# A two-layer hybrid decoder trunk: the first layer's attention interleaved with its input projection, and the turned mix split straight from PSUM

## The diff under test

- The input projection takes its slabs in the order 3, 4, 2, 0, 1, so that the window attention's columns come first. Slab 4 is the narrow one (272 columns).
- PE's program interleaves: the heads' transposes and the first window's scores go between quarters of the fourth slab, the first window's probabilities and values, the second window's scores and GLA's transposes between quarters of the fifth. Behind the fifth remain GLA's scores, its key-value products and states, its outputs and the second window's values. DVE, ACT and GpSimd are reordered to match.
- Window attention's turned queries and keys, probabilities and turned probabilities lie in the first two ring slots; the loads of the feed-forward's first two slabs wait for the mix to be turned.
- GpSimd multiplies the GLA's output gate by the norm's gain as soon as the gate is there. ACT sums the squares of GLA's outputs with its accumulator, one activation for each head, in place of an activation for each tile and a reduction on DVE. DVE applies the norm and the gate in one operation for each head and tile, in place of a DVE multiplication and two GpSimd ones.
- In both layers ACT rounds the turned mix from PSUM, and DVE subtracts from PSUM; the copy to SBUF is gone.
- `keep_busy` before the output projection of layer 0 goes from 13 matmuls to 6.

The diff, cut to its core:

```diff
-L0_ORDER = (2, 0, 3, 4, 1)
+L0_ORDER = (3, 4, 2, 0, 1)
...
+                if n in (L0_FFN, L0_FFN + 1):
+                    sp.wait_ge(mixT_done, 4)
...
+        VALUE_BANK = [1, 3, 6, 6, 6, 6]
+        SCORE_BANKS = [(4, 5), (0, 1, 4, 5), (0, 1, 2, 3), (0, 1, 2, 3), (2, 3), (2, 3)]
...
+        first_spare = ring[:, place(L0_PROJ), :]
+        first_spare2 = ring[:, place(L0_PROJ + 1), :]
+        probs = tuple(v.rearrange("p (h k) -> p h k", h=8) for v in (first_spare[:, 2048:4096], first_spare2[:, 0:2048]))
         probs += tuple(spare[:, 2048 * i:2048 * (i + 1)].rearrange("p (h k) -> p h k", h=8) for i in (0, 1, 0, 1))
-        probsT = [ws[:, c:c + 2048].rearrange("p (k h t) -> p k h t", k=2, h=8) for c in (2048, 2048, 0, 0, 0, 0)]
+        probsT = [v.rearrange("p (k h t) -> p k h t", k=2, h=8)
+                  for v in 2 * [first_spare2[:, 2048:4096]] + 4 * [ws[:, 0:2048]]]
+        qk_at = (first_spare[:, 0:2048], qkT)
...
-                keep_busy(ps[7], 6)
                 turn_mix(0, 1)
-                keep_busy(ps[7], 7)
+                keep_busy(ps[2], 6)
...
+            project0(0)
+            project0(1)
+            project0(2)
+            project0(3, (0,))
+            pe.wait_ge(proj_out, 6)
+            for tt in range(TT):
+                last = nc.tensor.transpose(ps[7][0:16, tt * P:(tt + 1) * P], pr[:, tt, GLOW:GLOW + 16], ident)
+            last.then_inc(gT_done, 1)
             pe.wait_ge(head_rows_ready, 1)
-            turn_q(SQ, ps[2:4])
+            turn_q(SQ, ps[4:6])
             pe.wait_ge(dup_ready, 1)
-            turn_k(ps[4:5])
-            pe.wait_ge(lin_scores_ready, 2)
+            turn_k(ps[6:7])
+            project0(3, (1,))
+            pe.wait_ge(gT_ready, 1)
+            pe.wait_ge(late_in, 64)
+            for tt in range(TT):
+                last = mm(ps[7][:, tt * 256:(tt + 1) * 256], gT[:, tt * P:(tt + 1) * P], gup[:, :],
+                          start=True, stop=True)
+            last.then_inc(z_done, 1)
             pe.wait_ge(head_T_ready, 3)
             pe.wait_ge(masks_ready, 3)
             scores(0)
...
+            project0(3, (2, 3))
+            pe.wait_ge(la_ready, 1)
+            for tt in range(TT):
+                mm(ps[6][:, tt * 256:(tt + 1) * 256], tri, la[:, tt, :], start=True, stop=True)
+                mm(ps[7][:, tt * 256:(tt + 1) * 256], same, la[:, tt, :], start=True, stop=True)
+                for hp in range(2):
+                    c = 4 * hp + 2 * tt
+                    last = mm(ps[0][:, c:c + 2], la[:, tt, hp * P:(hp + 1) * P], con[:, C_CH:C_CH + 2],
+                              start=True, stop=True)
+            last.then_inc(cum_done, 1)
+            pe.wait_ge(proj_out, 8)
+            project0(4, (0,))
+            turn_probs(0)
+            project0(4, (1,))
+            weigh_values(0)
+            project0(4, (2,))
+            pe.wait_ge(decay_ready, 1)
+            pe.wait_ge(pv_used, 1)
+            scores(1)
+            pe.wait_ge(gla_ops_ready, 1)
+            for src, bank in ((qin, ps[6]), (kin, ps[7])):
+                for hp in range(2):
+                    for tt in range(TT):
+                        c = (2 * hp + tt) * P
+                        last = nc.tensor.transpose(bank[:, c:c + P], src[:, tt, hp * P:(hp + 1) * P], ident)
+                last.then_inc(gla_T_done, 1)
+            project0(4, (3,))
+            pe.wait_ge(gla_T_ready, 2)
+            for tt in range(TT):
+                linear_scores(0, ps[6:8], tt, tt, tt)
+            pe.wait_ge(lin_scores_ready, 2)
+            pe.wait_ge(proj_out, 10)
+            for c in range(3):
+                r = 64 * (c % 2)
+                for hp in range(2):
+                    last = mm(ps[KV_BANK[c]][:, hp * 256:(hp + 1) * 256], kst[r:r + 64, c // 2, hp * P:(hp + 1) * P],
+                              pr[r:r + 64, c // 2, GV + hp * 256:GV + (hp + 1) * 256], start=True, stop=True)
+            last.then_inc(kv_done, 1)
+            turn_probs(1)
             pe.wait_ge(state_ready, 1)
             linqT = linT[0][0]
             for tt in range(TT):
@@ -984,15 +1000,8 @@
                             last = mm(o, linqT[:, hh // 2, c * 64:(c + 1) * 64], state[:, c - 1, hh, :],
                                       start=False, stop=True)
                 last.then_inc(lin_out_done, 1)
...
-            pe.wait_ge(probs_ready, 1)
-            scores(1)
-            turn_probs(0)
-            pe.wait_ge(lin_used, 2)
-            weigh_values(0)
-            turn_probs(1)
+            weigh_values(1)
             turn_mix(0, 0)
-            pe.wait_ge(pv_used, 1)
-            weigh_values(1)
             out_projection0()
...
+            def upper_mix(layer, tt):
+                for b in range(2):
+                    act.wait_ge(mixT_done, 4 * layer + 2 * tt + b + 1)
+                    A(xhi[:, 4 * b:4 * b + 4, tt * P:(tt + 1) * P], ps[4 * tt + b][:, :].rearrange("p (c t) -> p c t", c=4),
+                      ACT.Copy).then_inc(xhi_ready, 1)
...
+            act.wait_ge(proj_out, 4)
+            head_squares(SQ, 10)
             upper_parts(IN0_Q + 12, 4)
             copy0(2)
+            act.wait_ge(head_rows_ready, 1)
+            for d in range(2):
+                ins = A(dup[:, :, 0:2, d, :], pr[:, :, SK:SK + 128].rearrange("p t (g c) -> p t g c", g=2), ACT.Copy)
+            ins.then_inc(dup_ready, 1)
+            upper_parts(IN0_Q + 16, 1)
+            copy_turned(0, [(4, 0), (5, 512), (6, 1024)])
+            upper_parts(IN0_Q + 17, 1)
+            act.wait_ge(proj_out, 6)
+            for tt in range(TT):
+                A(pr[:, tt, GOUT:GOUT + 512], pr[:, tt, GOUT:GOUT + 512], ACT.Silu).then_inc(silu_ready, 1)
             act.wait_ge(z_ready, 1)
             step(A(tmp[:, :, :], eb[:, :, :], ACT.Exp, scale=-1.0))
             settle()
             A(tmp[:, :, :], tmp[:, :, :], ACT.Ln, bias=1.0).then_inc(softplus_ready, 1)
-            act.wait_ge(proj_out, 6)
-            for tt in range(TT):
-                A(pr[:, tt, GOUT:GOUT + 512], pr[:, tt, GOUT:GOUT + 512], ACT.Silu).then_inc(silu_ready, 1)
-            upper_parts(IN0_Q + 16, 4)
+            exps(0)
+            upper_parts(IN0_Q + 18, 2)
             copy0(3)
             act.wait_ge(cum_done, 1)
             act.wait_ge(dl_ready, 1)
             cum = ps[6][:, :].rearrange("p (t c) -> p t c", t=TT)
             A(eb[:, :, :], cum, ACT.Exp, scale=1.0 / 16)
             A(enb[:, :, :], cum, ACT.Exp, scale=-1.0 / 16)
-            A(dec, ps[4][:, 0:8], ACT.Exp, scale=1.0 / 16).then_inc(decay_ready, 1)
+            A(dec, ps[0][:, 0:8], ACT.Exp, scale=1.0 / 16).then_inc(decay_ready, 1)
             A(ebl[:, :, :], tmp[:, :, :], ACT.Exp, scale=1.0 / 16).then_inc(ebl_ready, 1)
-            act.wait_ge(proj_out, 8)
-            head_squares(SQ, 10)
-            copy0(4)
+            copy_probs(0)
             for i, dst in enumerate(linT[0]):
                 act.wait_ge(gla_T_done, i + 1)
-                A(dst, ps[2 + i][:, :].rearrange("p (j t) -> p j t", j=2), ACT.Copy).then_inc(gla_T_ready, 1)
-            act.wait_ge(head_rows_ready, 1)
-            for d in range(2):
-                ins = A(dup[:, :, 0:2, d, :], pr[:, :, SK:SK + 128].rearrange("p t (g c) -> p t g c", g=2), ACT.Copy)
-            ins.then_inc(dup_ready, 1)
-            copy_turned(0, [(2, 0), (3, 512), (4, 1024)])
-            exps(0)
-            for tt in range(TT):
-                act.wait_ge(lin_out_done, tt + 1)
-                A(linsq[0][:, tt, :], ps[6 + tt][:, :], ACT.Square).then_inc(lin_sq_ready, 1)
-            copy_probs(0)
+                A(dst, ps[6 + i][:, :].rearrange("p (j t) -> p j t", j=2), ACT.Copy).then_inc(gla_T_ready, 1)
+            copy0(4)
             exps(1)
             copy_probs(1)
+            for tt in range(TT):
+                act.wait_ge(lin_out_done, tt + 1)
+                for hh in range(4):
+                    ins = A(linsq[0][:, tt, hh * P:(hh + 1) * P], ps[6 + tt][:, hh * P:(hh + 1) * P], ACT.Square,
+                            accum_out=hss[:, 4 * tt + hh:4 * tt + hh + 1])
+                ins.then_inc(lin_sq_ready, 1)
+            upper_parts(OUT0_Q, 2)
+            upper_mix(0, 0)
             act.wait_ge(gated_ready, 2)
-            first_upper_parts(0, OUT0_Q)
+            upper_parts(OUT0_Q + 2, 2)
+            upper_mix(0, 1)
...
+            def lower_mix(layer, x0, tt):
                 for b in range(2):
-                    dve.wait_ge(mixT_done, 4 * layer + 2 * tt + b + 1)
-                    V.tensor_copy(x32[:, 4 * b:4 * b + 4, tt * P:(tt + 1) * P],
-                                  ps[4 * tt + b][:, :].rearrange("p (c t) -> p c t", c=4)).then_inc(mixT_ready, 1)
-            def first_mixT(layer, n0, x0):
-                copy_mixT(layer, 0)
+                    dve.wait_ge(xhi_ready, x0 + 2 * tt + b + 1)
+                    part = (slice(None), slice(4 * b, 4 * b + 4), slice(tt * P, (tt + 1) * P))
```

(153 more changed lines are left out.)

12 lines of the change are left out of this document (3 added, 9 removed).

## The program it belongs to

```python
D_MODEL = 1024; BATCH = 1; SEQ = 256; DEPTH = 2; HEAD_DIM = 64
GLA_HEADS = 4; GLA_DK = 64; GLA_DV = 128; GLA_CHUNK = 64
SWA_Q_HEADS = 8; SWA_KV_HEADS = 2; SWA_WINDOW = 128
D_FF = 2816; N_EXPERTS = 8; TOP_K = 2; D_FF_EXPERT = 3584

def gla_chunked(q, k, v, log_alpha):
...
    b = jnp.cumsum(gc, axis=3)
    b_last = b[:, :, :, -1:, :]
    q_in = qc * jnp.exp(b)
    k_in = kc * jnp.exp(-b)
    k_state = kc * jnp.exp(b_last - b)
    causal = jnp.tril(jnp.ones((C, C), dtype=bool))
    scores = jnp.where(causal, jnp.einsum('nbhtd,nbhsd->nbhts', q_in, k_in), 0.0)
    o_intra = jnp.einsum('nbhts,nbhsv->nbhtv', scores, vc)
...
    def step(state, inp):
        qi, ks, vv, dec = inp
        out = jnp.einsum('bhtd,bhdv->bhtv', qi, state)
        state = dec[..., None] * state + jnp.einsum('bhsd,bhsv->bhdv', ks, vv)
        return state, out

def even_mixer(xn, positions, w_in, gla_gate_up, gla_gate_bias, gla_out_norm,
               swa_q_norm, swa_k_norm, swa_sinks, w_out):
    proj = (xn @ w_in).astype(jnp.float32)
    gq, gk, gv, g_low, g_out, sq, sk, sv = _split(proj, L0_SPLITS)
...
    log_alpha = jax.nn.log_sigmoid(g_low @ gla_gate_up + gla_gate_bias).reshape(B, T, GLA_HEADS, GLA_DK) / GLA_GATE_NORM
    o_gla = gla_chunked(gq, gk, gv, log_alpha)
    o_gla = rmsnorm(o_gla, gla_out_norm).reshape(B, T, GLA_HEADS * GLA_DV) * jax.nn.silu(g_out)
    sq = rope(rmsnorm(sq...), positions, ROPE_DIM, ROPE_THETA)
    sk = rope(rmsnorm(sk...), positions, ROPE_DIM, ROPE_THETA)
    o_swa = banded_window_attention(sq, sk, sv, SWA_WINDOW, swa_sinks)
    mixed = jnp.concatenate([o_gla, o_swa], axis=-1)
    return mixed.astype(xn.dtype) @ w_out
```

## The kernel as it stood

| | |
|---|---|
| time, median of 3 | 1490.5 us (1488.94 to 1491.47) |
| the profiled execution | 1488.56 us |
| span of its trace | 1486.7 us |
| PE busy | 1434.7 us (96%) |
| PE weight load busy | 1200.9 us (81%) |
| DVE busy | 1193.5 us (80%) |
| ACT busy | 1020.7 us (69%) |
| GpSimd (POOL) busy | 53.1 us (4%) |
| granted PE clock, mean | 0.986 of full |

### Its profile

The page is one execution under the profiler, slowest core; times in us unless marked ns, Lnnn a source line. Parts: engine busy times, 40 slices in busy tenths (PEclk is TensorE's granted clock), DMA queues, the critical chain, the costliest instruction groups (busy, mean ns, idle before and its releaser), DMA issues.

```text
span 1486.7 us, 20369 instructions
## 1 busy us (share of the span) xinstructions
PE 1434.7 (96%) x7380; PEld 1200.9 (81%) x7386; DVE 1193.5 (80%) x1384; ACT 1020.7 (69%) x1259; POOL 53.1 (4%) x41
## 2 busy tenths in 40 slices
PE   7969999999999899999999999999999999999997
PEld 5856999987887788878888888888888888888885
DVE  5556555555767599989999999999999999999996
ACT  5644444445435288877888888888788888888885
POOL 0120000000111000000000000000000000000000
PEclk9989999999999999999999999999999999999999
DMA  9193353446301999999999999999999999999980
GB/s 348 49 338 113 118 204 133 142 160 212 113 8 46 394 366 378 387 325 378 384 344 394 396 343 390 397 362 368 396 387 347 394 391 340 396 394 343 393 311 16
DMA packets 186718, 434.75 MB, mean 292 GB/s; under 512 B 5520, under 2 KB 13856, under 8 KB 186656
## 3 DMA queue, kind: packets, MB, share of 16 engines
q1 hardware_dynamic: 182736, 425.61, 77.5%
q0 software_dynamic: 2160, 7.87, 2.2%
q10 hardware_dynamic: 1760, 0.45, 0.2%
HBM read 427.62 MB, written 6.29 MB: 292 GB/s over the span
## 4 chain that ended last, share of the span: by engine, by line
PE 90%; DVE 6%; ACT 2%; issue 1%; POOL 1%; DMA 0%; POOLq 0%; SPq 0%; ACTq 0%; DVEq 0%
PE ps L1185 21%; PE ps L1187 21%; PE ps L1186 21%; PE ps L880 3%; PE ps L878 3%; PE ps L879 3%; PE ps L717 2%; PE ps L718 2%; PE ps L719 2%; PE ps L1203 2%; PE ps L862 1%; PE ps L863 1%; PE ps L864 1%; DVE flo L1764 1%; PE ps L1023 1%
## 5 line engine op out<-in xcount | busy, mean ns | idle before, releaser
L2221 DVE TENSOR_TENSOR wlo<-ring,whi 128x1024 fp32r<-128x1024 f32 x672 | 811.7, 1224 | 61.0 <-ACT whi L1540 12.8
L1540 ACT ACTIVATE whi<-ring 128x1024 fp32r<-128x1024 f32 x672 | 714.1, 1066 | 168.1 <-PE ps L1187 167.6
L1185 PE MATMUL ps<-whi,xehi 128*128 128x512 f32 x896 | 354.1, 395 | 1.8 <-DVE wlo L2221 1.5
L1187 PE MATMUL ps<-wlo,xehi 128*128 128x512 f32 x896 | 349.8, 390 | 0.0
L1186 PE MATMUL ps<-whi,xelo 128*128 128x512 f32 x896 | 349.6, 390 | 0.0
L1185 PEld LDWEIGHTS ps<-whi,xehi 128*128 128x128 f32 x896 | 168.6, 188 | 35.9 <-DVE wlo L2221 1.6
L1187 PEld LDWEIGHTS ps<-wlo,xehi 128*128 128x128 f32 x896 | 168.6, 188 | 35.6
L1186 PEld LDWEIGHTS ps<-whi,xelo 128*128 128x128 f32 x896 | 168.9, 188 | 33.7
L1764 DVE TENSOR_TENSOR flo<-ring,fhi 128x1024 fp32r<-128x1024 f32 x78 | 95.2, 1224 | 92.6 <-ACT fhi L1367 92.6
L1185 PE MATMUL ps<-whi,ehhi 128*128 128x512 f32 x384 | 151.6, 395 | 0.0
L1187 PE MATMUL ps<-wlo,ehhi 128*128 128x512 f32 x384 | 149.7, 390 | 0.0
(11 more groups left out here) (335 smaller groups left out, 1682.5 us busy)
## 6 DMA issues: line engine op xcount, KB each, us to landing
ring<-exp_w_gate_dram SPq DMA_DIRECT2D x56, 2048.0 KB, 9.9
ring<-exp_w_up_dram SPq DMA_DIRECT2D x56, 2048.0 KB, 9.9
ring<-exp_w_down_dram SPq DMA_DIRECT2D x56, 2048.0 KB, 10.0
ring<-ffn_w_gate_dram SPq DMA_DIRECT2D x5, 2048.0 KB, 8.9
ring<-ffn_w_up_dram SPq DMA_DIRECT2D x5, 2048.0 KB, 8.9
ring<-ffn_w_down_dram SPq DMA_DIRECT2D x5, 2048.0 KB, 7.8
ring<-w_in_o_dram SPq DMA_DIRECT2D x5, 2048.0 KB, 7.8
ring<-w_in_e_dram SPq DMA_DIRECT2D x3, 2048.0 KB, 18.5
```

Source lines behind the costliest of these rows:

```text
L1185: mm(bank, hi, whi[:, q, cols], start=start, stop=False)
L1187: return mm(bank, hi, wlo[:, q, cols], start=False, stop=stop)
L1540: A(whi[:, q, :], ring[:, place(n), q * 1024:(q + 1) * 1024], ACT.Copy).then_inc(whi_ready, 1)
L2221: V.tensor_tensor(wlo[:, q, :], ring[:, place(MOE + r), q * 1024:(q + 1) * 1024], whi[:, q, :].bitcast(F32), ALU.subtract).then_inc(wlo_re ...
```

## A guess before measuring

PE was taken as the limit over most of the span, but small DVE, ACT and GpSimd chains in layer 0's mixer. Savings of 6 + 2.5 = 8.5 us, with 1 us kept back, gave 1483 us, range 1476 to 1489.5.

## Measured

The kernel needs nearly the same time, 0.47% less.

The change took the kernel from 1490.5 us to 1484.7 us (medians of 7 runs each, 1480.1 to 1485.1 after). The ratio is 0.9953, with a 95% interval of 0.9939 to 0.9967: 5.8 us by the medians, 7.0 by the ratio. The profiled execution took 1484.94 us, with a span of 1482.8 us: it is one of the slower ones after, as the one before (1488.56 us) was one of the faster, so the two traces stand only 3.9 us apart.

The account below looks back on a forecast made before the run.

Parts of the forecast that it names:

- the 1 us kept back for it: Whole kernel: 1 us of the saving held back for a colder clock behind the shorter run of filler matmuls.
- Step 1: Layer 0's mixer: weaving attention work between slab quarters starts the output projection at 111.5 us, 6 us earlier.
- Step 2: Layer 0's input projection: 8 us of PE work moved ahead and 5 us of in-order waits, ending near 87 us.
- Step 3: Layer 0, behind the input projection: GLA's remaining pieces, the gating, turning and split take an estimated 24 us.
- Step 4: Layer 1: two copies of 1.29 us per token tile leave the chain, some 2.5 us saved in all.
- The strongest other side: Layer 0's weave: in-order waits cost 16 us, not 5, with the clock falling; time near 1494 us; slower given 0.07.
- The later loads of the feed-forward's first slabs: Layer 0's mixer to feed-forward: the later slab loads have some 35 us to land, so the feed-forward stays as it is.

## Review

### Why the prediction was right in its total and wrong in its parts

**The main cause.** The change saves 5.8 us, from 1490.5 to 1484.7 us, and it owes most of this to the split of the turned mix straight from PSUM. The split alone, put into the kernel before, saves 4.1 us (1486.2 us). All the rest of the change without the split (the weave for short, with the new squares, gating and fillers, and the copies to SBUF kept) costs 1.6 to 1.9 us (1492.1 us; ratio to before 1.0013, interval 1.0004 to 1.0022). On top of the split the weave does bring something: 1.5 us by the medians (1486.2 to 1484.7), 3.6 by the ratios. Put together the two save more than the sum, since the weave makes layer 0's copies dearer. On top of the weave the split saves 4.5 us in layer 0 and 2.9 us in layer 1. Without the weave a trace shows 1.7 us at layer 0's output projection and 3.3 us in layer 1.

Why the weave alone brings nothing is to be read from PE's waits. From 40 us to the first matmul of layer 0's output projection they add up to 14.1 us in the kernel before and to 15.0 us in the weave with copies. They are 12.4 us in the kernel after, and 8.3 us in that kernel with the first window's exponentials put behind ACT's copy of the fourth slab's product. Waits for probabilities and masked scores shrank, and others took their place: 3.8 us for a copy by ACT inside the projection, and 4.2 us (1.6 with the split) for the lower part of the mix.

**The total.** 1483 us was forecast, with 1476 to 1489.5 as the range; 1484.7 was measured. That the total was met within 1.7 us is in part luck: the 6 us credited to the weave came for the most part of layer 0's split, which had no term, as the weave alone loses time, and the clock took more than the 1 us kept back for it.

**Step 1, the weave of layer 0 brings 6 us: wrong as an account, by its omission of the split.** The forecast put the turning and the split of layer 0's mix among the pieces behind the projection, gave the missing copies of layer 0 no term of their own, and credited all 6 us to the weave. In the trace the output projection of layer 0 begins 2.3 us earlier (115.39 for 117.67), not 6. With the copies put back in layer 0 alone its first matmul is at 117.82. With copies in both layers it is at 114.73, as GLA's outputs happened to run at full clock there, but 13 slow matmuls follow, and the residual add behind the projection comes only 0.4 us earlier than before (139.81 for 140.18). In the kernel before, the first half of the mix was turned ahead of the second window's value matmuls, 3.8 us of PE work, and DVE copied and split it under them; PE waited 0.2 us in the end. The order of PE in the kernel before, the turning (L737) and then the values (L842):

```profile
108.13 1.04 PE L737 MATMUL ps<-con,xn 128*128 128x128 f32 x8
109.17 3.76 PE L842 MATMUL ps<-pr,ws 128*128 128x64 f32 x32
```

The weave turns both halves after all values, back to back, so that four copies, two weight quarters, four roundings and four subtractions stand with nothing but the transposes and 6 filler matmuls over them. From the second window's values to the first matmul of the output projection that takes 7.3 us with copies (PE waits 4.2 us, and begins at half the clock) and 4.7 us with the split from PSUM (PE waits 1.6 us, full clock).

**Step 2, the projection ends near 87 us, 8 us of work and 5 us of waits: nearly right in size, wrong in the cause.** It ended at 88.5. That is 15.9 us later than before (72.65; the forecast counted from 74.3, 1.7 us behind the fifth slab's last matmul). The waits inside are 3.8 + 0.9 = 4.7 us, of which 0.8 stood before too; the clock that falls in the 3.8 us wait adds 2.4 us, as the next twelve matmuls take 5.4 us rather than 3.0; what is left, 15.9 - 3.9 - 2.4 = 9.6 us, is attention work. The forecast named the head norm on DVE and the gate's logarithm. The head norm cost 0.9 us and the logarithm caused no wait of its own: it was done as PE came to it. The wait is for ACT's copy of the fourth slab's product, which stood in ACT's queue behind the first window's exponentials. ACT was busy from 53.4 us on without a gap. Its timeline in the kernel after (start us, us, line, operation):

```profile
54.52 1.28 ACT L1442 ACT_TABLE_LOAD   x1
...
56.98 1.28 ACT L1444 ACT_TABLE_LOAD   x1
58.28 0.63 ACT L1444 ACTIVATE ws<-ws 128x512 f32<-128x512 f32 x1
58.93 1.28 ACT L1446 ACT_TABLE_LOAD   x1
60.22 0.63 ACT L1446 ACTIVATE ws<-ws 128x512 f32<-128x512 f32 x1
60.88 1.28 ACT L1350 ACT_TABLE_LOAD   x1
...
65.02 2.03 ACT L1376 ACTIVATE pstage<-ring 128x1024 fp32r<-128x1024 f32 x2
66.91 1.30 ACT L1316 ACTIVATE pr<-ps,sm 128x512 f32<-128x512 f32 x2
```

Four table loads of 1.28 us each, one for each change between SiLU, exponential and logarithm, and 2.8 us of exponentials stand ahead of the copy that PE needs. With only the exponentials moved behind that copy the kernel took 1480.1 us, 4.6 us less by the medians (3.9 by the ratios): PE's wait went from 3.8 us to a new one of 1.1 us, and the clock stayed full. So the weave as made gives away in this one place more than the 1.5 to 3.6 us that it brings. The Trainium skill, page "ScalarE: Activation LUTs", section "What ACT_TABLE_LOAD costs", states about 1283 ns for the load and some 1380 ns for a drain at each change of the set. The trace agrees with the load and shows no drain: each load begins within 0.03 us of the end of the activation before it, and the next activation within 0.03 us of the load's end.

**Step 3, 24 us remain behind the projection: 26.9 us.** In the trace of the kernel after, GLA's output matmuls ran at a clock of 0.60 for 6.5 us. In the trace of the weave with copies they ran at full clock, and the stretch from the last transposes of the second window's probabilities to GLA's squares took 4.5 us for 7.4. At full clock the pieces would have come to the forecast's 24 us (26.9 - 2.9). The term that was mis-sized is the clock: the forecast had kept 1 us back for it in all, and its falls in layer 0 alone cost 2.4 + 2.9 us in this execution.

**Step 4, layer 1 gains 2.5 us by dropping the copies: right, if a little small.** Timed with and without the copies in layer 1 on top of the weave, it is 2.9 us by the medians (1492.1 and 1489.2). From the end of the feed-forward to layer 1's last residual add the kernel before and the weave with copies and 13 fillers took 163.1 us each, and the two kernels with the split whose scores and output projection of layer 1 kept their clock (the split alone, and the kernel after with copies in layer 0) took 159.8 us each: 3.3 us. The others had a fall of the clock in this stretch: the weave with copies and 6 fillers in layer 1's scores (0.66 at 425 to 435 us, 165.7 us in all), the kernel after in layer 1's output projection (0.86 at 470 to 480 us, 161.4), and the kernel with the exponentials moved in the scores (0.77 at 415 to 425 us, 162.4). The kernel before, too, ran a part of the first half of that projection at a lower clock (0.83 at 470 to 480 us), so that the 3.3 us are copies and clock together. Between the traces of the kernels before and after only 1.7 us are to be seen.

**The strongest other side, waits of 16 us inside the weave:** it did not come; they were 4.7 us, 7.1 with the clock.

**The later loads of the feed-forward's first slabs** were held to be harmless, and were: PE has no wait for a DMA behind 10 us in the trace after.

### What to carry to other kernels

When work is woven into a stream of matmuls, write down for every wait of TensorE what stands ahead of the awaited operation in its own engine's queue; an operation that frees a PSUM bank or feeds the next matmul goes ahead of work that is needed later, and here that order alone was worth 4.6 us by the medians, 3.9 by the ratios. Look also at what the weave uncovers: a transform that used to run under a matmul (here the copy, rounding and subtraction of the turned mix) may stand bare after it, and is then worth shortening even if it cost little before. Timing the split alone, the rest alone and both together showed that the part that looked minor carried the gain.

### What the runs showed of the hardware that was not expected

Where the granted clock falls differs between kernels that differ by a few operations, and each fall cost 1.1 to 2.9 us (the feed-forward's first matmuls at 0.21 us for 0.12 the least, 1.1 us between kernels with the weave and 1.8 us between the two without; GLA's outputs the most). Behind a wait of 3.8 us a 512-column matmul took 0.43 us instead of 0.23, which are the two levels of 1.2 and 2.4 GHz; behind one of 1.6 us (the kernel after, output projection) it did not. The length of the wait alone does not tell: ahead of GLA's outputs PE waits 2.6 us both in the kernel after, where they ran at 0.60, and in the weave with copies, where they ran at 1.00. Behind the same wait of 4.2 us seven matmuls were slow in the kernel with copies in layer 0 alone and thirteen in the weave with copies in both.

GLA's outputs and the beginning of the output projection in the weave with copies (window, length, busy of each engine, granted clock, DMA share, GB/s); the outputs of the kernel after, in 99.0 to 105.5 us, had a clock of 0.60 and its output projection, from 115.4 us on, 1.00:

```profile
97.70:102.30 4.60, 4.54 (x63) 4.20 (x63) 1.07 (x4) 1.35 (x10) 0.00 (x0) 1.00 0.00 0
...
114.70:120.20 5.50, 5.47 (x13) 4.31 (x14) 2.85 (x3) 0.00 (x0) 0.00 (x0) 0.50 1.05 388
```

The weave with copies kept its clock at the outputs and lost it at the projection, the kernel after the other way round. The Trainium skill, page "TensorE: Matmul & The Clock Gate", section "What's actually happening", describes a gate that halves the clock after idleness; the traces agree with both levels (0.43 and 0.23 us). Thirteen filler matmuls of bf16 did not keep the clock through a wait of 3.5 us behind them. Two single traces can thus differ by 3 us in a stage for no reason in that stage: the executions of the kernel after spread over 1480.1 to 1485.1 us, and the 5.8 us rest on the timed runs, not on the 3.9 us between the two traces. Why a fall takes the one place or the other in a given kernel stays open.

The turned mix cost no more to read from PSUM than from SBUF. Lines of ACT and DVE around layer 0's output projection, for 128x512 each (busy us, mean ns); first the kernel after, then the kernel before:

```profile
L1406 ACT ACTIVATE xhi<-ps 128x512 fp32r<-128x512 f32 x4 | 2.2, 598 | 2.0 <-PE ps L748 2.0
L1799 DVE TENSOR_TENSOR xlo<-ps,xhi 128x512 fp32r<-128x512 f32 x4 | 2.6, 680 | 0.0
```

```profile
L1375 ACT ACTIVATE xhi<-qkT 128x512 fp32r<-128x512 f32 x4 | 2.5, 630 | 3.0 <-DVE qkT L1780 3.0
L1771 DVE TENSOR_TENSOR xlo<-qkT,xhi 128x512 fp32r<-128x512 f32 x4 | 2.6, 686 | 0.1
L1780 DVE COPY qkT<-ps 128x512 f32<-128x512 f32 x4 | 2.6, 685 | 0.8 <-PE ps L737 0.8
```

Rounding takes 598 ns from PSUM and 630 from SBUF, the subtraction 680 and 686: the copy of 685 ns bought nothing.
